# An encoder layer on 8 cores: P times V one step later, re-assigned PSUM banks, re-ordered loads and down rows

## The edit

Six things change.

- In the steps, P times V of item n - 3 runs behind the scores of item n, where P times V of item n - 2 ended step n. O goes to bank 3, P's transposes keep bank 2, and the ring has banks 4 to 7. The pooling map comes ahead of P's transposes.
- In the set-up, the matmul for the bias table comes before the two for the norm gains, and SyncE stores and re-loads the table ahead of xn tiles 2 and 3, w_pool and pool_scale; `wpl` is computed in step 2, its source lies where xr[1] does.
- Tiles 3 to 16 of x after attention are loaded for the norm by GpSimd's queue (tile 3 in step 31, tile t + 1 behind the norm of tile t), no longer by SyncE's.
- `down_order` puts all remaining norm transposes ahead of the last down tile of a group; it differs from before only in the group of tiles 12 and 13.
- In the gate and up of the group after a group's, the transposes and rows of PLE tiles come at c = 1, 6, 11 and 3, 8, 13 as before, but in the group of tiles 12 and 13 at 3, 9, 15 and 6, 12, 18.
- In the last group the PLE rows of tile 14 run between the two halves of down 16, and its tanh ahead of the squares of tile 16.

```diff
@@ -302,6 +301,21 @@
+    def down_order(g):
+
+        tiles, after = GROUPS[g], list(GROUPS[g + 1] if g < 5 else ())
+        out = []
+        for j, t in enumerate(tiles):
+            now = after if j == len(tiles) - 1 else after[:1]
+            out += [("norm", u) for u in now] + [("down", t)]
+            after = after[len(now):]
+        return out
+
+
+    PT_AT = {g: {5 * j + 1 if g != 4 else 6 * j + 3: t for j, t in enumerate(GROUPS[g - 1])} for g in range(1, 6)}
+    PR_AT = {g: {5 * j + 3 if g != 4 else 6 * j + 6: t for j, t in enumerate(GROUPS[g - 1])} for g in range(1, 6)}
+    PT_AT[0], PR_AT[0] = {}, {}
+
     def stat(kind, n):
@@ -309,7 +323,7 @@
     P = PsumCounts()
-    ring = itertools.cycle((3, 4, 5, 6, 7))
+    ring = itertools.cycle((4, 5, 6, 7))
@@ -482,7 +496,7 @@
             def p_times_v(a):
-                for s, v in P.take(("O", a), 2, (a_o, a + 1)):
+                for s, v in P.take(("O", a), 3, (a_o, a + 1)):
                     pe.wait_ge(s, v)
@@ -494,15 +508,15 @@
-                        out = PF[2][:, 0:256]
+                        out = PF[3][:, 0:256]
...
-                m.then_inc(full[2], 1)
...
+                m.then_inc(full[3], 1)
@@ -563,21 +577,21 @@
-            def down(g, j):
-                t = GROUPS[g][j]
+            def down(t, hf):
+                g = [g for g in range(6) if t in GROUPS[g]][0]
+                j = GROUPS[g].index(t)
...
-                for hf in range(2):
@@ -615,15 +629,15 @@
             pe.wait_ge(ld_identf, 16)
+            bank = next(ring)
+            P.take(("rel",), bank, (d_rsb, 1))
+            pe.wait_ge(ld_tab, 32)
+            pe.matmul(PF[bank][0:8, 0:256], tb32[0:32, :], oh[0:32, :], start=True, stop=True).then_inc(full[bank], 1)
             for j, i in enumerate((0, 2)):
...
                 pe.matmul(PF[bank][:, 0:8], gtmp2[j][0:8, :], identf[0:8, 0:8], start=True, stop=True).then_inc(full[bank], 1)
-            bank = next(ring)
-            P.take(("rel",), bank, (d_rsb, 1))
-            pe.wait_ge(ld_tab, 32)
-            pe.matmul(PF[bank][0:8, 0:256], tb32[0:32, :], oh[0:32, :], start=True, stop=True).then_inc(full[bank], 1)
             pe.wait_ge(d_ident, 1)
@@ -647,6 +661,8 @@
                     scores(n)
+                if 0 <= n - LAG - 1 < NITEM:
+                    p_times_v(n - LAG - 1)
                 if n == 0:
@@ -659,10 +675,10 @@
                     gate_up(0, c)
+                if 1 <= i < 9 and cc == 0:
+                    pool_map(i - 1)
                 if 0 <= n - LAG < NITEM:
                     p_transposes(n - LAG)
-                if 1 <= i < 9 and cc == 0:
-                    pool_map(i - 1)
                 if n in TR1_AT:
@@ -682,28 +698,26 @@
                     last_rows(n - 28)
-                if 0 <= n - LAG < NITEM:
-                    p_times_v(n - LAG)
                 if n in WO_AT and WO_AT[n] == 16:
...
             for g in range(6):
-                before = GROUPS[g - 1] if g > 0 else ()
                 for c in range(EARLY if g == 0 else 0, NFC):
                     gate_up(g, c)
-                    if c % 5 == 1 and c // 5 < len(before):
-                        ple_transposes(before[c // 5])
-                    if c % 5 == 3 and c // 5 < len(before):
-                        ple_rows(before[c // 5])
-                after = GROUPS[g + 1] if g < 5 else ()
-                for j in range(max(len(GROUPS[g]), len(after))):
-                    if j < len(after):
-                        norm_transposes("n2", after[j], 6 + j % 2)
-                    if j < len(GROUPS[g]):
-                        if g == 5 and j == 2:
-                            ple_transposes(14)
-                        down(g, j)
-                        if g == 5 and j == 2:
-                            ple_rows(14)
+                    if c in PT_AT[g]:
+                        ple_transposes(PT_AT[g][c])
+                    if c in PR_AT[g]:
+                        ple_rows(PR_AT[g][c])
+                for what, t in down_order(g):
+                    if what == "norm":
+                        norm_transposes("n2", t, 6 + GROUPS[g + 1].index(t) % 2)
+                    elif t == 16:
+                        ple_transposes(14)
+                        down(16, 0)
+                        ple_rows(14)
+                        down(16, 1)
+                    else:
+                        down(t, 0)
+                        down(t, 1)
             for t in (15, 16):
@@ -724,7 +738,7 @@
                     src = xn[0]
-                    act.wait_ge(ld_x1, 16 * (t + 1))
+                    act.wait_ge(*((ld_x1, 16 * (t + 1)) if t < 3 else (ld_x1g, 16 * (t - 2))))
                 if n > 1:
@@ -920,29 +934,28 @@
+                    if t == 16:
+                        ple_copy(14)
+                        ple_cast(15)
+                        ple_tanh(14)
...
-                    if t == 15:
-                        ple_copy(14)
-                        ple_cast(15)
-            ple_tanh(14)
@@ -1180,6 +1189,9 @@
                     norm_cols("n2", TR2_AT[n])
+                if n == 2:
+                    dve.wait_ge(ld_wpl, 32)
+                    dve.tensor_tensor(out=wpl[:], in0=wplf[:], in1=psb[:], op=ALU.mult).then_inc(d_wpl, 1)
                 if n == 5:
@@ -1202,23 +1214,20 @@
-                    if g == 5 and j == 2:
-                        ple_copy(14)
...
-                        ffn_norm(GROUPS[g][j])
-                if g == 5:
-                    ple_add(14)
...
+                for what, t in down_order(g):
...
+                        if t == 16:
+                            ple_copy(14)
+                            ple_add(14)
+                        ffn_norm(t)
@@ -1297,6 +1306,12 @@
                                    op=ALU.mult).then_inc(g_hb, 1)
+
+            def x1_load(t):
+
+                pool.wait_ge(*hb_done(16 + t))
+                pool.wait_ge(st_x1[t % 2], 16 * (t // 2 + 1))
+                pool.dma_start(out=xn[0][0:rows_of(t), :], in_=sc_x[t, 0:rows_of(t), :]).then_inc(ld_x1g, 16)
@@ -1331,6 +1346,7 @@
                 if n == 31:
+                    x1_load(3)
                     full_of(("stg", 1, 1))
@@ -1355,6 +1371,8 @@
                     norm_rows("n2", t)
+                    if t < 16:
+                        x1_load(t + 1)
                 for t in GROUPS[g]:
@@ -1400,24 +1418,25 @@
             xn_load(1)
-            xn_load(2)
-            sp.dma_start(out=wplf[:], in_=w_pool.rearrange("g d e -> d g e")).then_inc(ld_wpl, 16)
-            sp.dma_start(out=psb[:], in_=bass.AP(tensor=pool_scale.tensor, offset=0, ap=[[0, 128], [128, 4], [1, 128]])).then_inc(ld_wpl, 16)
             sp.wait_ge(d_rsb, 1)
             sp.dma_start(out=rb_dram[:, :], in_=rsb[0:8, :]).then_inc(st_rb, 16)
-            xn_load(3)
             sp.wait_ge(st_rb, 16)
...
             sp.dma_start(out=Hks[:], in_=bass.AP(tensor=rb_dram.tensor, offset=48, ap=[[256, 8], [1, 16], [1, 144]])).then_inc(ld_hk, 16)
+            xn_load(2)
+            xn_load(3)
             sp.wait_ge(ld_wA[1], 16)
             xn_load(4)
+            xn_load(5)
+            sp.dma_start(out=wplf[:], in_=w_pool.rearrange("g d e -> d g e")).then_inc(ld_wpl, 16)
+            sp.dma_start(out=psb[:], in_=bass.AP(tensor=pool_scale.tensor, offset=0, ap=[[0, 128], [128, 4], [1, 128]])).then_inc(ld_wpl, 16)
             sp.dma_start(out=invc[:], in_=c_invc[:, :]).then_inc(ld_invc, 16)
             sp.dma_start(out=spx[0:15, :, :], in_=spool.rearrange("b t c -> t b c")).then_inc(ld_spx, 16)
-            xn_load(5)
             xr_load(0)
             sp.dma_start(out=gb[:], in_=bass.AP(tensor=g_mix_post.tensor, offset=0, ap=[[0, 128], [1, 1024]])).then_inc(ld_gb[0], 16)
+            sp.wait_ge(d_wpl, 1)
             xr_load(1)
@@ -1447,15 +1466,10 @@
                 xs_load(t)
-            for g in range(6):
-                after = GROUPS[g + 1] if g < 5 else ()
-                for t in after[0:1]:
-                    x1_load(t)
-                for t in (GROUPS[g - 1] if g > 0 else ()):
+            for g in range(1, 6):
+                for t in GROUPS[g - 1]:
                     y_store(t)
                     xs_load(t + 3)
-                for t in after[1:]:
-                    x1_load(t)
             for t in GROUPS[5]:
```

More of the change, by code:

```diff
@@ L163, in build_program @@
     bias_s = sb("bias_s", [128, 145], F32)
-    Sb = [sb("Sb0", [128, 4, 193], F32)]
-    Sb1_at = place["at"]
-    Sb.append(sb("Sb1", [128, 4, 193], F32))
+    Sb = [sb("Sb%d" % i, [128, 4, 193], F32) for i in range(2)]
     Pn = [sb("Pn%d" % i, [128, 4, 256], BF16) for i in range(2)]
@@ L179, in build_program @@
     place["at"] += 8192
+    xr1_at = place["at"]
     xr = [xr0, sb("xr1", [128, 1024], F32)]
@@ L197, in build_program @@
     junk_mp = [nc.alloc_sbuf_tensor_at("junk_mp%d" % i, [128, 512], BF16, offset=tmp_at + 1024 * i) for i in range(2)]
```

(68 more changed lines are left out.)

## What the kernel has to compute

```python
# _finish_layer, _prompt_attention and the pooling, for one layer
z = rmsnorm(x) @ w_in                        # (.., 1280) -> q 8x64 | k 2x64 | v 2x64 | u 512
s = q @ k.T / 8 + bias                       # a 64-row chunk sees its own and the two chunks before
m = max(max(s), sink)
w = exp(s - m) / (sum(exp(s - m)) + exp(sink - m))
a = w @ v
diff = trailing_mean(u, windows 2/4/8/16 by channel group) - u
pl = (diff @ w_pool per group) * pool_scale
x = x + rmsnorm(concat([a, pl]) @ w_out)
f = (silu(h @ w_ffn_gate) * (h @ w_ffn_up)) @ w_ffn_down      # h = rmsnorm(x)
x = x + rmsnorm(f)
y = x + sigmoid(x @ w_ple_gate) * (p @ w_ple)
```

## Where the time went without the edit

| quantity | value |
|---|---|
| time, median of 3 runs | 933.78 us (933.4 to 934.35) |
| the profiled execution: its time, and the span of its slowest core | 937.53 us, 936.0 us |
| spans of the 8 cores | 921.8 to 936.0 us |
| mean granted TensorE clock, by core | 0.953 to 0.965 of full speed |
| PE busy over the span | 810.7 us (87%) |
| DVE, ACT, POOL busy over the span | 39%, 34%, 22% |
| the steps, 120 to 240 us: PE, DVE, ACT, POOL busy | 99.3, 83.9, 87.2, 66.9 us of 120 |
| a DVE operation on 128x1024 in the last part (L1130) | 1.23 us |
| last tanh of ACT on 128x1024 (L867) | 1.03 us |

### Its profile

How to read it: one execution, slowest core, us unless ns; L and a number is a source line. 1 busy time by engine, 2 the same in 40 slices (tenths; PEclk the granted TensorE clock), 3 DMA queues, 4 the chain that set the end, 5 groups by cost and what they waited for, 6 DMA issues and landing times.

```text
span 936.0 us, 15853 instructions; the slowest of 8 cores (921.8 to 936.0 us)
## 1 busy us (share of the span) xinstructions
PE 810.7 (87%) x5304; PEld 487.2 (52%) x5304; DVE 364.9 (39%) x577; ACT 321.8 (34%) x779; POOL 202.6 (22%) x265
## 2 busy tenths in 40 slices
PE   1568888778878896699999999999999998799984
PEld 1356665555544453345554555555554775467532
DVE  3065667767765532133222332232322331323132
ACT  2125767777754221113231232222320432132121
POOL 2135355654452101210021001200020003000000
PEclk9877899999999998899999999999999999899997
DMA  9944598753227949911120022101120112010001
GB/s 185 179 135 84 122 172 196 172 149 114 92 90 121 210 90 195 192 48 46 55 86 28 4 71 92 48 0 53 48 90 1 49 60 71 1 51 35 1 24 34
DMA packets 38438, 81.72 MB, mean 87 GB/s; under 512 B 3794, under 2 KB 20042, under 8 KB 38361
## 3 DMA queue, kind: packets, MB, share of 16 engines
q0 software_dynamic: 21136, 25.99, 18.6%
q1 hardware_dynamic: 16921, 54.53, 17.4%
q10 hardware_dynamic: 304, 0.19, 0.1%
HBM read 89.03 MB, written 17.66 MB: 114 GB/s over the span
## 4 chain that ended last, share of the span: by engine, by line
PE 69%; DMA 8%; POOL 7%; issue 7%; DVE 5%; ACT 3%; DVEq 0%; ACTq 0%; POOLq 0%; SPq 0%
PE PS L578 17%; PE PS L563 15%; PE PS L556 15%; PE PS L613 7%; PE PS L538 5%; DMA xn<-sc_x 3%; PE PS L400 3%; POOL Pn L1286 2%; PE PS L606 2%; DMA Hks<-rb_scratch 2%; POOL stats L1245 1%; PE PS L383 1%; POOL winA L1273 1%; DMA rb_scratch<-rsb 1%; DVE xr L1004 1%
## 5 line engine op out<-in xcount | busy, mean ns | idle before, releaser
L556 PE MATMUL PS<-hT,wg 128*128 128x384 bf16 (+2 forms) x1056 | 182.4, 316 | 21.8 <-ACT sg L830 16.2
L563 PE MATMUL PS<-hT,wu 128*128 128x384 bf16 (+2 forms) x1056 | 182.6, 317 | 7.6 <-DVE xr L1004 7.5
L556 PEld LDWEIGHTS PS<-hT,wg 128*128 128x128 bf16 x1056 | 102.7, 99 | 79.1 <-issue 24.1
L563 PEld LDWEIGHTS PS<-hT,wu 128*128 128x128 bf16 x1056 | 104.2, 99 | 65.4 <-issue 11.3
L1103 DVE TENSOR_TENSOR actT<-PS,sg 128x384 bf16<-128x384 f32 (+2 forms) x116 | 60.1, 518 | 187.5 <-PE PS L563 142.3
L830 ACT ACTIVATE sg<-PS 128x384 f32<-128x384 f32 (+2 forms) x116 | 53.3, 459 | 139.1 <-PE PS L556 101.5
L400 PE MATMUL PS<-hT,wA 128*128 128x256 bf16 (+1 forms) x576 | 81.4, 301 | 10.8 <-DMA wA<-w_in 8.1
L1242 POOL TENSOR_SCALAR stats<-stats 128x1 f32<-128x1 f32 (+1 forms) x51 | 12.7, 248 | 323.9 <-ACT hb L730 151.3
L1286 POOL TENSOR_TENSOR Pn<-Sb,stats 128x768 bf16<-128x768 f32 (+3 forms) x36 | 47.6, 1323 | 127.5 <-DVE stats L1068 120.1
L1112 DVE SCALAR_TENSOR_TENSOR PS<-PS,stats,gb 128x1024 f32<-128x1024 f32 (+1 forms) x17 | 22.0, 1292 | 130.6 <-POOL stats L1245 130.6
L400 PEld LDWEIGHTS PS<-hT,wA 128*128 128x128 bf16 x576 | 58.8, 106 | 27.1 <-issue 15.2
(11 more groups left out here) (151 smaller groups left out, 1035.9 us busy)
## 6 DMA issues: line engine op xcount, KB each, us to landing
xn<-sc_x SPq DMA_DIRECT2D x27, 512.0 KB, 3.4
xn<-x_p SPq DMA_DIRECT2D x16, 512.0 KB, 6.5
xr<-x_p SPq DMA_DIRECT2D x16, 512.0 KB, 3.7
sc_x<-xr SPq DMA_DIRECT2D x16, 512.0 KB, 4.5
y_p<-xn SPq DMA_DIRECT2D x11, 512.0 KB, 2.6
wg<-w_gate POOLq DMA_DIRECT2D x4, 1024.0 KB, 11.7
wu<-w_up POOLq DMA_DIRECT2D x4, 1024.0 KB, 18.0
wA<-w_in POOLq DMA_DIRECT2D x2, 1280.0 KB, 29.6
```

Source lines behind the costliest of these rows:

```text
L556: m = pe.matmul(PF[gbank][:, 0:n], wg[blk][:, k, cc:cc + 128], hT2[:, k, 0:n], start=(k == 0), stop=(k == 7))
L563: m = pe.matmul(PF[ubank][:, 0:n], wu[blk][:, k, cc:cc + 128], hT2[:, k, 0:n], start=(k == 0), stop=(k == 7))
```

## Timing with the edit

The edit cost 0.56% of the run time.

The changed kernel takes 938.66 us where the kernel before takes 933.78 us, each the median of three runs; over all the runs compared the ratio is 1.0056 (95% interval 1.0036 to 1.0076). It is slower by half a per cent. In some executions of either kernel a few cores run at a lower clock than the rest; those that this made plainly longer are left out of every ratio, and where others bear on a number the text gives the clocks.

A forecast was written before the change was run, and what follows sets the result against it. It took TensorE in the attention steps as held by short hand-overs, with DVE, ACT and POOL as the next limit. The terms -14 + 5 - 5 - 6 - 4 + 7 gave -17 us, so 917 us, range 902 to 929.

The forecast's parts named there:

- the smaller ring of PSUM banks: Attention steps: with four banks, the 7.5 us that gate and up matmuls wait for the mix residual grows by about 5 us.
- P times V one step later and a bank of its own for its result O: Attention steps: waits of 13.3 us for O's copy and 7.6 us for P's transposes can go; 14 us counted as gain.
- The slower outcome that I named: Whole kernel: steps give back only 4 us, ring costs 10, start gains nothing, tile 4 15 us late; 945 us, chance 0.10.
- The start: Start: bias scratch ahead of later loads takes perhaps 5 of the 8.2 us wait for Hks; later tiles 2 and 3 limit it.
- The stall in the first FFN group: First FFN group: tile 4's load, behind the last weights in GpSimd's queue, lands near 400 and adds 7 us.
- The boundary to the last group: Boundary to the last group: tile 16's transposes ahead of down 13 remove the 5.7 us wait for hT; 6 us less.
- The tail: Tail: tile 14's tanh and two additions run behind the second half of down 16; 4 us less.

## Afterwards

### Why the prediction was wrong

The forecast was 917 us, 17 us less; the kernel became 0.56% slower. Two terms of the sum failed, each by about 10 us: what the smaller ring of PSUM banks costs, and what P times V one step later and a bank of its own for its result O give back.

**The main cause: the ring of PSUM banks went from five to four, in the steps in which TensorE had no time to spare.** The w_out rows of a tile hold two banks until VectorE's mix residual has read them, in the step after. With five banks the next three users find a free one, with four only two. With the ring cut to four banks and nothing else changed, the stretch of the kernel before from item 24 to the last mix residual went from 125.5 to 137.9 us on the median core, and that from item 4 to item 24 from 145.7 to 149.1 us. The whole kernel took 2.35% longer (1.29 to 3.41%), but in two of those three runs two cores had a clock of 0.924 to 0.929 as well; the run without such cores took 949.46 us, 1.6% longer. In the changed kernel the late stretch is 138.8 us. With five banks given back and O in the shared bank again it is 127.0 us, and the changed kernel as a whole becomes 0.74% faster than before (0.2 to 1.28%), at 928.7 us. With the later P times V alone, on the kernel before, the stretch is 127.8 us, so it is the ring and not the new order. I had put 5 us on this, from a 7.5 us wait of the gate and up matmuls in the profile before; it measured 12.4 us in the late steps and 3.4 us more ahead of them. The step that failed is the size: I read the wait that one bank fewer would lengthen, but not the waits that it would make or multiply elsewhere, for the projections, V's rows and the pooling map. All waits for the mix residual went from 14.3 to 38.9 us. The slower outcome that I named did put 10 us on the smaller ring, with only 4 us of gain in the steps, and I gave it one chance in ten.

**A third to a half of that loss is the clock.** From item 24 to the last mix residual PE was idle 6.9 us more (24.2 against 17.3 us), but the stretch is 13.3 us longer: the same matmuls were busy longer, by 4.8 us in the median of the cores' busy times (109.2 to 114.0 us) or by 6.4 us if the two medians are subtracted, while the time at the granted clock of 1.2 GHz grew from 5.8 to 25.0 us. The rows of the slowest core from item 30 to the last mix residual, in the kernel before and then in the changed one (stretch, its length, busy us of PE, PEld, DVE, ACT and POOL, granted clock, DMA share, GB/s):

```profile
275.00:355.00 80.00, 70.39 (x426) 38.96 (x427) 39.65 (x80) 27.08 (x82) 13.23 (x21) 0.98 0.69 139
```

```profile
273.00:360.00 87.00, 71.47 (x396) 37.77 (x398) 39.86 (x80) 25.36 (x78) 14.05 (x22) 0.91 0.66 129
```

The clock falls from 0.98 to 0.91 of full speed, and PE's idle time grows from 9.6 to 15.5 us; no single wait for the mix residual is over 4.0 us there. The Trainium skill, in "TensorE: Matmul & The Clock Gate", Part 1 on the HAM clock gate, says that the throttled state is the default and that activity releases it. These rows agree in direction, 5.9 us more idle time and a clock lower by 0.07. On the slowest core of the changed kernel the clock falls to 1.2 GHz six times between item 24 and the last mix residual, at 246, 263, 284, 304, 321 and 359 us, each time right behind stops of TensorE that add up to 1.5 to 3.1 us; on that of the kernel before it falls once, at 288 us, behind 2.4 us of stops. Over the kernels the two go together as well: with five banks the stretch has 5.8 to 6.8 us at 1.2 GHz, with four 17.6 to 25.0 us. That the stops are the cause is argued from this order and this agreement; no run changed the clock alone.

**The 14 us that I expected of the later P times V and of O's own bank were not there.** This is the other term that failed. The later P times V alone, with the shared bank and five banks in the ring, left the kernel where it was, at 0.999 (0.9967 to 1.0013), and TensorE's wait for the copy of O grew from 13.3 to 17.2 us. In the changed kernel the waits did vanish, 13.3 us for O's copy and 10.6 of 14.4 us for the copies of P's transposes and of V. But from item 4 to item 24 the median core takes 144.3 us instead of 145.7 us, because the waits for the mix residual took their place. Against the kernel before with the ring of four, which takes 149.1 us there, it is 4.8 us less. So the own bank and the new order, with the smaller edits that also lie between these two kernels, gave some 5 us there, and the ring took 3.4 us of it back. I had taken two thirds of the sum of two waits, as if only the load of the other engines stood behind them. What the own bank would be worth without a bank taken from the ring stays open: there are eight banks, and it was not tried.

**The start came out in size, not by the wait that was named.** Five us were forecast, all from the wait for Hks, the bias table's way back from DRAM; 6.3 us came at item 0. But on the slowest cores that wait only went from 8.2 to 6.4 us, while the first projection's wait for its weights (wA) went from 8.1 to 3.2 us. Which of the re-ordered loads did that was not tried, so the agreement is in part luck. By item 4 the gain is 3.6 us; the forecast said that later arrival of tiles 2 and 3 would limit it, which no run shows by itself.

**The stall in the first FFN group was right.** The forecast was that tile 4's row, behind the weights in GpSimd's queue, would cost 7 us; the stage grew by 7.8 us, and with the loads back on SyncE's queue it takes 64.6 and not 74.3 us. The load takes 29.23 us in one queue and 9.10 us in the other, there too with the last weights still on their way. So it is the place in the queue, not the load of the DMA engines. The Trainium skill, in "DMA: Bandwidth & Descriptors", the section on queues, rings and completion order, says that each DMA engine takes the descriptors of a ring in order and goes round the queues by packets; the two durations agree with it.

**The boundary to the last group came out at the forecast size, for more than the forecast reason.** Six us were forecast from putting tile 16's transposes ahead of the last down rows; the wait of 5.7 us for them fell to 0.3 us, and group 4 (tiles 12 and 13) took 7.3 us less. But with the same order and the loads on SyncE's queue it took 88.0 us, 3.9 us more than before, since tile 15's row then waited behind the store of y of tile 11, whose PLE rows the change had moved back. The new order needed the other queue, and the same move of the loads that costs 9.7 us in the first group is worth 11.2 us here.

**The tail lost what it gained.** The forecast was 4 us less, as tile 14's tanh and additions run behind the second half of down 16. They do. But VectorE's copy of tile 15's p rows stands behind the norm of tile 16, which now comes later by the 4.8 us of the PLE rows moved ahead of it: TensorE waits 5.3 us for that copy. So the last two stages together became 0.9 us longer. With the copy moved ahead of the norm the last one takes 24.8 us, not 31.1, and the two together 5.4 us less than before: the gain was there, behind this one copy. I had followed the chain of tile 14 and not the one that would be last once it was gone.

The change has a gain in it, then, that these two things hid. With five banks in the ring and this one copy moved, and the stall of the first FFN group left as it is, the changed kernel is 1.66% faster than before (1.4 to 1.92%), at 921.33 us.

### What to carry to other kernels

A PSUM bank given to one user is taken from another: before you do it, list who holds the ring's banks longest (here w_out's rows, until a residual one step later) and count how many users come between, in each stage, and above all in the one where TensorE has no idle time. A wait that a profile names tells what came last, not what it is worth: try the edit that should end it by itself, as the later P times V was tried here, before you put a number on it. When loads change queues, look at every place where the queue is long, since the same move cost 9.7 us in one stage and saved 11.2 us in another.

### What the runs showed of the hardware

Short stops of TensorE went with a loss greater than their length. In the late steps 6.9 us of added idle time came with 19.2 us more at the granted clock of 1.2 GHz, and the stretch grew by 13.3 us; with the ring of five banks restored it had 6.8 us at that clock and took 127.0 us. No stop for the mix residual was longer than 4.5 us there, and the clock fell behind stops that added up to 1.5 to 3.1 us.

A 512 KB row took 29.23 us to land behind 2.5 MB of weights in GpSimd's queue, and 9.10 us in SyncE's queue while the same weights were still landing.
